# Two filler products of 480 columns in every round of the RWKV states

## What was changed

In each round with an inversion one filler product goes ahead of the level-2 product `pe_x`, and one ahead of the level-4 product `pe_z`. Each stands behind the waits of the product that it precedes, and writes the first bank which that product then overwrites.

```diff
-    def pe_z(pe, n, b):
+    def pe_z(pe, n, b, steady_at=None):
         if b == LEVELS[0]:
             DVEm.wait(pe, n, "rb")
         else:
             ACTm.wait(pe, n, f"x{b // 2}")
         x_ = X0 if b == LEVELS[0] else X
+        if steady_at == b:
+            keep_busy(pe, 1, IN_BANK[0])
         PEm.done(products(pe, [(bank[IN_BANK[p_]][hr[e], col64(t)], MT[hr[p_], e, t, :], x_[hr[p_], t, e, :], p_, e)
...
-    def pe_x(pe, n, b):
+    def pe_x(pe, n, b, steady_at=None):
         DVEm.wait(pe, n, f"z{b}")
         ACTm.wait(pe, n, f"xt{b // 2 if b > 2 else 0}")
+        if steady_at == b:
+            keep_busy(pe, 1, IN_BANK[0])
...
             if inv:
-                pe_x(pe, n, 2)
+                pe_x(pe, n, 2, 2)
             if run:
                 pe_state(pe, j, 4)
...
             if inv:
-                pe_z(pe, n, 4)
+                pe_z(pe, n, 4, 4)
                 pe_xt(pe, n, 2)
```

## The computation

```python
def _rwkv7_scan(r, w, k, v, a, b):
    def step(S, inp):
        r_t, w_t, k_t, v_t, a_t, b_t = inp
        sa = jnp.einsum('bhij,bhj->bhi', S, a_t)
        S = (S * w_t[:, :, None, :]
             + sa[..., None] * b_t[:, :, None, :]
             + v_t[..., None] * k_t[:, :, None, :])
        y = jnp.einsum('bhij,bhj->bhi', S, r_t)
        return S, y
...
    _, y = lax.scan(step, S0, xs)
```

## The kernel as it stood

| what | value |
|---|---|
| median of 3 runs | 2022.66 us (2020.37 to 2025.48) |
| profiled execution, its own time | 2022.43 us |
| span of its profile | 2020.5 us |
| TensorE (PE) busy | 1950.6 us, 97%, 14618 matmuls |
| VectorE (DVE) busy | 1044.6 us, 52% |
| ScalarE (ACT) busy | 801.4 us, 40% |
| share of PE in the chain that ended last | 86% |
| mean granted clock of TensorE | 0.982 |

### Profiler output for the unedited kernel

One profiled execution on the slowest core, in us unless ns is written; L12 is line 12 of the kernel. 1 busy time (PEld: TensorE's weight loads), 2 busy tenths in 40 slices (PEclk: granted clock), 3 DMA queues, 4 the chain that ended last, 5 costly groups with the idle time before them and its releaser, 6 DMA issues.

```text
span 2020.5 us, 35416 instructions
## 1 busy us (share of the span) xinstructions
PE 1950.6 (97%) x14618; PEld 1579.7 (78%) x14618; DVE 1044.6 (52%) x1521; ACT 801.4 (40%) x1229; POOL 174.0 (9%) x191
## 2 busy tenths in 40 slices
PE   6998999999999999999989999999999999999997
PEld 5776788888886777787878788888867887888886
DVE  6788765554325654677745534432265464444323
ACT  4345233333225545677645322322245353233221
POOL 1100000000024000000001111111100101111110
PEclk8999989999999999899999999999999999999998
DMA  8544223333332232000012233343122223333321
GB/s 316 184 131 145 84 73 93 95 102 110 100 92 71 63 94 78 11 11 7 8 57 74 84 95 102 94 115 100 56 84 74 84 84 94 96 101 105 101 86 42
DMA packets 313905, 181.62 MB, mean 90 GB/s; under 512 B 18717, under 2 KB 306611, under 8 KB 313780
## 3 DMA queue, kind: packets, MB, share of 16 engines
q1 hardware_dynamic: 308354, 162.82, 27.2%
q0 software_dynamic: 4608, 16.78, 2.6%
q10 hardware_dynamic: 818, 0.21, 0.0%
HBM read 177.69 MB, written 2.10 MB: 89 GB/s over the span
## 4 chain that ended last, share of the span: by engine, by line
PE 86%; DVE 6%; ACT 4%; issue 3%; ACTq 0%; POOL 0%; DVEq 0%; POOLq 0%
PE bank L261 23%; PE bank L263 23%; PE bank L262 23%; PE bank L2384 4%; PE bank L2929 1%; PE bank L1320 1%; DVE wlo L246 1%; PE bank L1322 1%; PE bank L1321 1%; PE bank L606 1%; PE bank L3039 1%; PE bank L2935 1%; ACTq L801 0%; ACT whi L239 0%; PE bank L2995 0%
## 5 line engine op out<-in xcount | busy, mean ns | idle before, releaser
L246 DVE TENSOR_TENSOR wlo<-raw,whi 128x1024 fp32r<-128x1024 f32 (+1 forms) x251 | 327.4, 1304 | 645.5 <-ACT whi L239 645.5
L239 ACT ACTIVATE whi<-raw 128x1024 fp32r<-128x1024 f32 (+1 forms) x251 | 280.6, 1119 | 637.9 <-PE bank L263 631.4
L261 PE MATMUL bank<-fh_hi,whi 128*128 128x512 f32 x991 | 387.7, 391 | 4.4 <-DVE wlo L246 3.5
L263 PE MATMUL bank<-fh_hi,wlo 128*128 128x512 f32 x991 | 386.3, 390 | 0.0
L262 PE MATMUL bank<-fh_lo,whi 128*128 128x512 f32 x991 | 386.1, 390 | 0.0
L261 PEld LDWEIGHTS bank<-fh_hi,whi 128*128 128x128 f32 x991 | 186.4, 188 | 46.0 <-DVE wlo L246 4.6
L262 PEld LDWEIGHTS bank<-fh_lo,whi 128*128 128x128 f32 x991 | 186.4, 188 | 38.9 <-issue 0.5
L263 PEld LDWEIGHTS bank<-fh_hi,wlo 128*128 128x128 f32 x991 | 186.3, 188 | 39.0
L261 PE MATMUL bank<-f_hi,whi 128*128 128x512 f32 x528 | 205.7, 390 | 0.0
L262 PE MATMUL bank<-f_lo,whi 128*128 128x512 f32 x528 | 205.4, 389 | 0.0
L263 PE MATMUL bank<-f_hi,wlo 128*128 128x512 f32 x528 | 205.4, 389 | 0.0
(11 more groups left out here) (524 smaller groups left out, 3186.7 us busy)
## 6 DMA issues: line engine op xcount, KB each, us to landing
raw<-in_w_up_dram SPq DMA_DIRECT2D x44, 512.0 KB, 3.5
raw<-in_ffn_w_gate_dram SPq DMA_DIRECT2D x44, 512.0 KB, 3.6
raw<-in_ffn_w_up_dram SPq DMA_DIRECT2D x44, 512.0 KB, 3.6
raw<-in_ffn_w_down_dram SPq DMA_DIRECT2D x32, 704.0 KB, 4.4
late<-in_ada_w_dram POOLq DMA_DIRECT2D x32, 512.0 KB, 4.1
raw<-in_rwkv_w_rkv_dram SPq DMA_DIRECT2D x24, 512.0 KB, 3.7
raw<-in_w_down_dram SPq DMA_DIRECT2D x16, 704.0 KB, 4.4
early<-in_ada_w_dram SPq DMA_DIRECT2D x16, 512.0 KB, 14.3
```

Source lines behind the costliest of these rows:

```text
L239: act.activation(halves_of(at)[0][:, 0:kts * P], raw_unit(at, kts), ACT.Copy).then_inc(hi_ready, 1)
L246: dve.tensor_tensor(lo[:, 0:kts * P], raw_unit(at, kts), hi[:, 0:kts * P].bitcast(F32), ALU.subtract)\
L261: pe.matmul(dst, hi, rhs_hi(k), start=first and k == 0, stop=False)
L263: mm = pe.matmul(dst, lo, rhs_hi(k), start=False, stop=last and k == kts - 1)
```

## Measured

New time over old: 1.0026, so close to no change.

| kernel | median us | lowest to highest | runs |
|---|---|---|---|
| before | 2022.21 | 2019.78 to 2025.48 | 9 |
| with the two fillers | 2027.86 | 2026.45 to 2031.13 | 9 |

The ratio is 1.0026, with a 95% interval of 1.0017 to 1.0036. The change costs 5.65 us between the medians: within 0.3% of the time before, but more than noise. The profiled execution has a span of 2025.4 us, against 2020.5 us.

A forecast was written before the change was run, and what follows sets the result against it. TensorE's own queue of small products was taken as the limit in the rounds. Added work of 2.5 us minus about 1.3 us of clock given back, rounded to 1 us up, gave 2023.8 us, range 2018 to 2028.

The forecast's parts named there:

- TensorE's own queue is the limit, so a filler is paid almost in full: In the rounds, TensorE's queue of small products sets the limit; a filler between its pieces costs nearly its full time.
- A filler takes 0.22 us: At both filler places in 8 rounds: 480 columns take about 0.22 us, sixteen products 3.5 us, about 2.5 us after hiding.
- The part that should have hidden: Where VectorE's or ScalarE's answer ends the next wait, a filler hides: a quarter to a third off the 3.5 us.
- The first filler has one chance in three to hold the clock of the first round: First round, near 810.32 us: the filler may save the full clock, worth 4 us, one chance in three, 1.3 us average.
- The other fall of the clock: In the stretch from 920 us, 3.2 us at 1.2 GHz: its going could return 1.6 us.

## Review

### Why the prediction was right, and where its sum was off

Forecast were 2023.8 us in a range of 2018 to 2028, most likely within 0.3% of before. Measured were 2027.86 us, 5.65 us over the 2022.21 us of before, 0.26% by the ratio of all runs. So the range held, with 0.14 us to spare, and so did the verdict; but the forecast loss of about 1 us was too small by more than 4 us. That it stayed in the range is in part luck: the work added cost about 7 us, almost three times the 2.5 us of the forecast, and some of that was made up by low clock that is missing in the trace after and that the fillers are not shown to have removed.

- **"TensorE's own queue is the limit, so a filler is paid almost in full."** Right. In the chain of waits after, both fillers stand with 0.42 and 0.41 us. With two fillers at each place the second added 0.22 us to the way to the next product and 0.44 us to a round for the pair, and no wait swallowed any of it. The two rows read for it, at 957.04 and 957.57 us in the chain of before, are the level-2 products and what follows them, though, and the filler stands ahead of them. There, too, a piece of TensorE led straight into the next, up to 957.04 us:

```profile
956.98 0.06 PE bank L3104 x2
```

- **"A filler takes 0.22 us, because products of 512 columns start 0.23 us apart; sixteen cost 3.5 us, about 2.5 us after what hides."** This is the term that failed. It measured 0.87 us a round for the pair, so about 7.0 us for eight rounds (8 x 0.87, an estimate: the first round is counted like the others). The spacing of 0.23 us was read where products of equal form follow one another over the whole array in one number format. At the fillers' places the neighbours are 64x64 products in plain float32, and a filler is a 128x128 product in float32r. With both fillers cut from 480 to 16 columns a filler still held the next product back 0.20 us, and a round lost 0.45 us of the 0.87. So half of the price is columns and half is a break in the flow of the small products.
- **What the break is made of.** TensorE loads a product's weights, its 128x128 or 64x64 operand, by an instruction of their own, which the profile lists too. The table has what each kind of inserted product did: us from its start to the next group's first product, us of the load of its own weights, and the part of a round that the inserted products touch, two of them in each round. A product in plain float32 is recorded with two passes and two loads.

| inserted at each place | to the next product | its weight load | part of a round |
|---|---|---|---|
| nothing (before) | | | 4.16 |
| 16 columns, one quadrant, float32 | 0.01 | 0.19 | 4.31 |
| 16 columns, one quadrant, float32r | 0.15 | 0.13 | 4.50 |
| 16 columns, whole array, float32r | 0.20 | 0.19 | 4.61 |
| 16 columns, whole array, float32 | 0.32 | 0.30 | 4.89 |
| 480 columns, one quadrant, float32r | 0.36 | 0.13 | 4.92 |
| 480 columns, whole array, float32r (the change) | 0.41 to 0.42 | 0.19 | 5.03 |

Where neither number format nor tile size differs from the neighbours (64x64, float32), the weight load runs beside other loads and the product is almost unseen. Where either differs, the next group begins only once the load is done: 0.15, 0.20 and 0.32 us for loads of 0.13, 0.19 and 0.30 us. So the filler's weight load, hidden otherwise, stands alone in the queue. From 4.31 us, the change of format alone costs 0.19 us and that of size alone 0.58 us. They don't add: with both the part is 4.61 us, where the product in float32r has one pass and one load in place of two. Once the format changes, the whole array costs 0.11 us more than a quadrant, about the difference of two weight loads (2 x 0.06 us). The step from 4.16 to 4.31 us is not resolved, as single rounds of before run from 3.92 to 4.31 us.

The Trainium skill, TensorEngine Tiling (Array Packing), section Tiling Modes, says "Changing tiling mode (not just tile) drains the TensorE". The trace agrees: with tile size alone changed, 4.89 against 4.31 us. That a change of number format alone breaks the flow too, 4.50 against 4.31 us, the section doesn't say. What in the engine forces either is not shown.

- **The part that should have hidden** (a quarter to a third) did not hide: the second of two fillers cost 0.22 us, as much as its columns.
- **"The first filler has one chance in three to hold the clock of the first round, 1.3 us on average."** It did not hold it. The time at 1.2 GHz in that round shortened from 13.6 to 10.2 us and the round by 0.4 us. Twice the filler work left 10.2 us, and 16 columns in one quadrant 10.4 us, so the work of the filler is not what the clock answered to. The other fall of the clock, near 926 us, which cost its round about 1.2 us (5.40 against 4.16 us), is missing in the profile after, but also in every profile with 16 columns. As before has one profile here, it isn't shown that an inserted product shortened the one or removed the other; why they differ stays open. Over all runs the mean granted clock is 0.9832 before (26 runs, from 0.979 to 0.985) and 0.9836 after (9 runs, from 0.982 to 0.985), a difference worth about 0.8 us and well within that spread.

The main cause of the outcome: sixteen products of 480 columns stand in TensorE's own queue, where nothing hides them, and each costs about 0.44 us, half for its columns and half for breaking a run of small products of another format and size. In the two traces the seven rounds with a chain and an inversion grew by 5.9 us and the first round shrank by 0.4 us, 5.5 us together; measured were 5.65 us, by the ratio between 3.4 and 7.3 us. The parts explain most of it: 7 x 0.87 us less the 1.2 us of the fall that is missing are 4.9 of the 5.9 us. The rest lies in three of the seven rounds after, whose touched part was longer than the median by 0.2 to 0.4 us (5.24, 5.25 and 5.39 us), and in idle time of TensorE, 4.8 us in the seven rounds against 4.4 us.

### What to carry to other kernels

Price an inserted product by what its neighbours are, not by its spacing among its own kind: where it differs from them in number format or tile size, add the load of its weights to its columns (0.13 to 0.30 us here, by form). If TensorE has to be kept busy among small products, a filler of their format and tile size was the cheap one here, with 16 columns. With 480 columns it was not tried, and in plain float32 these would go through in two passes. Behind the waits, as here, all of the filler is paid; a place in a gap where TensorE waits anyway was not tried. And look whether the clock is low at that place at all: before, it was low in the first round and in one of the seven others, so there was little to win for fillers in all of them.

### What the runs showed of the hardware that was not expected

- Small products in quadrants flow into one another so far that two groups are mixed in order of start. A single product of 16 columns in float32r between them ended that, with 0.26 us from the start of the group ahead to it and 0.15 us on to the next, against 0.17 and 0.01 us for one in plain float32 in the same quadrant.
- Where a filler differed in format or tile size, the next group's weight loads started 0.02 to 0.03 us behind the end of the filler's own load if it had 16 columns: 0.15, 0.21 and 0.33 us behind its start for loads of 0.13, 0.19 and 0.30 us, the same at both places in all seven rounds. Where it differed in neither, they started 0.04 to 0.06 us behind the start of its loads of 0.19 us.
- A filler in one quadrant in float32r (64x64, 480 columns) is hardly cheaper than one over the whole array: 0.36 against 0.42 us to the next product. No product of the next group started sooner than that, in any quadrant.
- A filler of 16 columns in plain float32 over the whole array held the next product back 0.32 us, more than one in float32r over the whole array (0.20 us): it is recorded with two passes and two weight loads.
